# Experts' gate and up products in pairs of 512 columns, with weight rows of 4 KB

**Profiler page.** How to read it: one execution, slowest core, us unless ns; L and a number is a source line. 1 busy time by engine, 2 the same in 40 slices (tenths; PEclk the granted TensorE clock), 3 DMA queues, 4 the chain that set the end, 5 groups by cost and what they waited for, 6 DMA issues and landing times.

```text
span 2120.9 us, 24636 instructions
## 1 busy us (share of the span) xinstructions
PE 1999.7 (94%) x9771; PEld 1616.1 (76%) x9771; DVE 1562.0 (74%) x1706; ACT 1298.4 (61%) x1541; POOL 25.4 (1%) x20
## 2 busy tenths in 40 slices
PE   5999999989989999899699999999999999999997
PEld 2666689977778888677587787878878787787875
DVE  6567578745655544566598998989989898998985
ACT  5366365545644443555376776867767676776864
POOL 1000000000000000000000000000000000000000
PEclk8999999999999999899799999999999999999999
DMA  9367445544245555243298998989989898998983
GB/s 336 126 230 266 160 158 193 185 159 139 103 171 183 180 190 186 99 154 125 80 331 335 356 375 304 377 318 361 371 309 373 323 358 326 354 370 307 373 325 116
DMA packets 249881, 534.68 MB, mean 252 GB/s; under 512 B 8306, under 2 KB 44146, under 8 KB 249632
## 3 DMA queue, kind: packets, MB, share of 16 engines
q1 hardware_dynamic: 248368, 528.91, 69.5%
q0 software_dynamic: 720, 2.88, 0.4%
q10 hardware_dynamic: 672, 1.25, 0.2%
HBM read 531.93 MB, written 1.06 MB: 251 GB/s over the span
## 4 chain that ended last, share of the span: by engine, by line
PE 82%; DVE 11%; ACT 4%; issue 2%; DMA 1%; ACTq 0%; SPq 0%; DVEq 0%
PE main L486 73%; DVE wlo L1555 5%; PE X L486 4%; PE Y L486 3%; ACT whi L1205 1%; PE Y L985 1%; DMA raw<-in_ada_w 1%; ACT xn L1236 1%; DVE al L1546 1%; PE X L985 0%; DVE work L1946 0%; DVE work L1829 0%; DVE work L1841 0%; DVE xn L1530 0%; DVE work L1843 0%
## 5 line engine op out<-in xcount | busy, mean ns | idle before, releaser
L1555 DVE TENSOR_TENSOR wlo<-raw,whi 128x1024 fp32r<-128x1024 f32 x994 | 1178.2, 1231 | 256.8 <-ACT whi L1205 249.0
L1205 ACT ACTIVATE whi<-raw 128x1024 fp32r<-128x1024 f32 x994 | 995.0, 1053 | 445.4 <-PE main L486 368.2
L486 PE MATMUL main<-whi,al 128*128 128x512 f32 x1504 | 599.8, 399 | 28.6 <-DVE al L1546 7.9
L486 PE MATMUL main<-whi,ah 128*128 128x512 f32 x1504 | 590.9, 393 | 0.0
L486 PE MATMUL main<-wlo,ah 128*128 128x512 f32 x1504 | 590.3, 392 | 0.0
L486 PEld LDWEIGHTS main<-whi,al 128*128 128x128 f32 x1504 | 285.8, 190 | 90.5 <-issue 33.5
L486 PEld LDWEIGHTS main<-whi,ah 128*128 128x128 f32 x1504 | 285.3, 190 | 61.2
L486 PEld LDWEIGHTS main<-wlo,ah 128*128 128x128 f32 x1504 | 286.2, 190 | 57.4
L486 PE MATMUL main<-whi,gl 128*128 128x512 f32 x560 | 223.6, 399 | 12.8 <-DVE wlo L1555 12.8
L486 PE MATMUL main<-whi,gh 128*128 128x512 f32 x560 | 221.3, 395 | 0.0
L486 PE MATMUL main<-wlo,gh 128*128 128x512 f32 x560 | 221.2, 395 | 0.0
(11 more groups left out here) (252 smaller groups left out, 1430.1 us busy)
## 6 DMA issues: line engine op xcount, KB each, us to landing
raw<-in_moe_w SPq DMA_DIRECT2D x338, 1024.0 KB, 6.0
raw<-in_dense_w SPq DMA_DIRECT2D x42, 1024.0 KB, 5.0
raw<-in_w_in SPq DMA_DIRECT2D x40, 1024.0 KB, 5.2
raw<-in_ada_w SPq DMA_DIRECT2D x24, 1024.0 KB, 7.1
raw<-in_w_up SPq DMA_DIRECT2D x22, 1024.0 KB, 5.2
raw<-in_w_down SPq DMA_DIRECT2D x11, 1024.0 KB, 4.9
raw<-in_w_o SPq DMA_DIRECT2D x8, 1024.0 KB, 5.3
raw<-in_ple_gate_w SPq DMA_DIRECT2D x8, 1024.0 KB, 5.4
```

The costliest lines, as they stand in the source:

```text
L486: ins = nc.tensor.matmul(out, lhsT, rhs, start=start, stop=stop)
L1205: fn(whi[:, s, half], raw[:, r, half], ACT.Copy).then_inc(sem, 1)
L1555: last = V.tensor_tensor(wlo[:, s, half], raw[:, r, half], whi[:, s, half].bitcast(F32), ALU.subtract)
```

**Old kernel.**

- median of 3 runs: 2120.51 us (2117.59 to 2122.04)
- profiled execution, its time and span: 2122.64 us, span 2120.9 us
- PE (TensorE matmuls) busy: 1999.7 us, 94%
- DVE (VectorE) busy: 1562.0 us, 74%
- ACT (ScalarE) busy: 1298.4 us, 61%
- POOL (GpSimd) busy: 25.4 us, 1%
- 1350 to 1470 us, in the experts: PE, DVE, ACT busy: 118.40, 105.99, 87.30 of 120 us
- the same stretch: granted clock, DMA share, rate: 1.00, 0.94, 344 GB/s

**Task.**

```python
D_FF_2 = 3584; N_EXPERTS = 8; TOP_K = 2

def swiglu(x, w1, w3, w2):
    return (jax.nn.silu(x @ w1) * (x @ w3)) @ w2

def moe_swiglu(x, router_w, w1, w3, w2):
    xt = x.reshape(bsz * s_len, d)
    logits = (xt @ router_w).astype(jnp.float32)
    top_vals, top_idx = lax.top_k(logits, TOP_K)
    gates = jax.nn.softmax(top_vals, axis=-1)
    combine = jnp.sum(jax.nn.one_hot(top_idx, N_EXPERTS, dtype=jnp.float32)
                      * gates[..., None], axis=1).astype(x.dtype)
    out = jnp.zeros_like(xt)
    for e in range(N_EXPERTS):
        out = out + combine[:, e:e + 1] * swiglu(xt, w1[e], w3[e], w2[e])
    return out.reshape(bsz, s_len, d)
```

**Patch.** Gate and up of chunks 0 to 5 go in pairs: the four units of a product (gate, then up) have 256 rows x 1024 columns each, 4 KB a row, and each serves two PSUM banks, one for each chunk; chunk 6 stays alone, in units as before. One `turn` moves eight tiles of both chunks (four for chunk 6), and one eviction each of ScalarE and VectorE takes all of them. The numbers given to `e_result` and `keep_up` are new: more units are split before most evictions, one more before the gathered tokens' eviction. The rest `xl` is taken by VectorE, behind two more splits, and no longer by GpSimd. The DMA queue also counts up a semaphore that nothing waits for. `NF` is 7, `NP` 3, `KD` 8, `KF` 28, `UE` 42.

```diff
-        E_USES = {0: 4, 1: 4, 2: 4, 3: 4, X: 6, Y: 5}
+        NP = NF // 2
+        E_USES = {0: 4, 1: 4, 2: 4, 3: 4, X: 5, Y: 3}
         def e_at(name, n=0):
             if name in ("up", "gate"):
-                b = (2 * n + (name == "up")) % 4
-                return b, n // 2
-            return {"rows": (Y if n else X, 0), "share": (X, 1), "y": (2 + n, 3), "gather": (X, 5),
+                if n == NF - 1:
+                    return int(name == "up"), NP
+                return 2 * (name == "up") + n % 2, n // 2
+            return {"rows": (Y if n else X, 0), "share": (X, 1), "y": (2 + n, 3), "gather": (X, 4),
                     "turn": (X, 2 + n // 2) if n % 2 else (Y, 1 + n // 2)}[name]
+
+        def hidden_unit(n, name):
+            return 8 * NP + 2 * (name == "up") if n == NF - 1 else 8 * (n // 2) + 4 * (name == "up")
         def e_count(i, name, n=0):
...
                     pe.wait_ge(lo_ready, it * (2 * UE) + (n + 1))
                     return parts(n, kc, width)
-                def hidden(s, name, n):
-                    o = take(name, n)
-                    for kh in range(2):
-                        w = eunit(s + kh, 4, 512)
-                        for k in range(4):
-                            kk = 4 * kh + k
-                            last = mm3(o[:, :], (xh[:, kk, :], xl[:, kk, :]), cut(w, slice(None), k), kk == 0, kk == KD - 1)
+                def hidden(name, p):
+
+                    ns = range(2 * p, min(2 * p + 2, NF))
+                    kc = 8 // (2 * len(ns))
+                    os = [take(name, n) for n in ns]
+                    s = hidden_unit(2 * p, name)
+                    for q in range(KD // kc):
+                        w = eunit(s + q, kc, 512 * len(ns))
+                        for j, o in enumerate(os):
+                            for k in range(kc):
+                                kk = kc * q + k
+                                last = mm3(o[:, :], (xh[:, kk, :], xl[:, kk, :]),
+                                           cut(w, slice(None), k, slice(j * 512, (j + 1) * 512)), kk == 0, kk == KD - 1)
+                            if kk == KD - 1:
+                                full(last, name, ns[j])
                         free_units()
-                    full(last, name, n)
-
-                def turn(n):
-
-                    b, count = e_count(i, "up", n)
-                    pe.wait_ge(e_drained[b], count)
-                    o = take("turn", n)
-                    for c in range(4):
-                        last = tr(o[:, c * P:(c + 1) * P], hm[:, n % 2, c * P:(c + 1) * P], ident)
-                    full(last, "turn", n)
+
+                def turn(p):
+
+                    ns = range(2 * p, min(2 * p + 2, NF))
+                    for n in ns:
+                        b, count = e_count(i, "up", n)
+                        pe.wait_ge(e_drained[b], count)
+                    o = take("turn", p)
+                    for n in ns:
+                        for c in range(4):
+                            at = 4 * (n % 2) + c
+                            last = tr(o[:, at * P:(at + 1) * P], hm[:, n % 2, c * P:(c + 1) * P], ident)
+                    full(last, "turn", p)
                 pe.wait_ge(e_xgl, i + 1)
-                for n in range(NF):
-                    hidden(4 * n, "gate", n)
-                    if n == 0:
+                for p in range(NP + 1):
+                    hidden("gate", p)
+                    if p == 0:
                         pe.wait_ge(e_drained[2], i * E_USES[2] + 1)
                         pe.wait_ge(e_drained[3], i * E_USES[3] + 1)
...
                             last = tr(o[:, tt * P:(tt + 1) * P], pshare[:, tt, :], ident)
                         full(last, "share")
                     else:
-                        turn(n - 1)
-                    hidden(4 * n + 2, "up", n)
+                        turn(p - 1)
+                    hidden("up", p)
                 ys = [take("y", 0), take("y", 1)]
                 for t in range(KF // 2):
                     w = eunit(4 * NF + t, 2, D)
-                    if t % 2 == 0:
-                        b, count = e_count(i, "turn", t // 2)
+                    if t % 4 == 0:
+                        b, count = e_count(i, "turn", t // 4)
                         pe.wait_ge(e_drained[b], count)
                     for n in range(2):
                         for k in range(2):
...
                             full(last, "y", n)
                     free_units()
                     if t == 1:
-                        turn(NF - 1)
+                        turn(NP)
                     if t == 5:
                         pe.wait_ge(e_pick, i + 2)
                         take("gather")
...
             def expert_unit(e, s):
-                if s < 4 * NF:
+                if s < 8 * NP:
+                    w = a["moe_w1_2" if s % 8 < 4 else "moe_w3_2"][0]
+                    src = w[e, (s % 4) * 256:(s % 4 + 1) * 256, (s // 8) * D:(s // 8 + 1) * D]
+                elif s < 4 * NF:
                     w = a["moe_w1_2" if s % 4 < 2 else "moe_w3_2"][0]
                     src = w[e, (s % 2) * 512:(s % 2 + 1) * 512, (s // 4) * 512:(s // 4 + 1) * 512]
                 else:
...
             for s in range(2):
                 n = NU + s
                 sp.wait_ge(lo_ready, split_no[units[n - RAW]] + 1)
-                sp.dma_start(slot(n, 4, 512), expert_unit(0, s)).then_inc(raw_loaded[n % RAW], 16)
+                sp.dma_start(slot(n, 2, D), expert_unit(0, s)).then_inc(raw_loaded[n % RAW], 16)
             def pair_units(it, first):
...
                         e = (it * 2 + 2) % EXPERTS
                     n = NU + pos
                     sp.wait_ge(lo_ready, it * (2 * UE) + (NS + pos - RAW + 1))
+                    sp.sem_inc(unit_turn, 1)
                     src = expert_unit(e, pos % UE)
                     sp.dma_start(slot(n, src.shape[1], src.shape[2]), src).then_inc(raw_loaded[n % RAW], 16)
...
             rows = bass.AP(tensor=rel_dram.tensor, offset=rel_dram.offset, ap=[[1, P], [RELV, HEADS], [1, S]])
             pool.dma_start(relrev, rows).then_inc(loaded["relrev"], 16)
             pool.dma_start(consts[:, C_GE:], a["shape_consts"][:, C_GE:]).then_inc(loaded["consts"], 16)
-
-            def gathered_lo(i):
-
-                pool.wait_ge(e_xgh, i + 1)
-                nc.gpsimd.tensor_tensor(xl, xg, xh.bitcast(F32), ALU.subtract).then_inc(e_xgl, 1)
-
-            def passes(first):
-                if first == 0:
-                    for i in range(EXPERTS):
-                        gathered_lo(i + 1)
-                else:
-                    with pool.Fori(first // 2, (first + EXPERTS) // 2) as it:
-                        for odd in range(2):
-                            gathered_lo(it * 2 + (odd + 1))
-
-            passes(0)
-            pool.wait_ge(flag_ready, 1)
-            over = pool.value_load(flag[0:1, 0:1], min_val=0, max_val=1)
-            with pool.If(over == 1):
-                passes(EXPERTS)
         def wait_h(eng, m, tt):
...
                     act.wait_ge(e_filled[b], count)
                     return bank[b], e_drained[b]
-                def turned_h(n, c):
-                    o, _ = e_result("turn", n, c)
-                    fn(eh[:, 4 * n:4 * n + 4, :], o[:, 0:512].rearrange("p (c t) -> p c t", c=4), ACT.Copy).then_inc(e_hi, 1)
+                def turned_h(p, c):
+                    o, _ = e_result("turn", p, c)
+                    n = min(8, KF - 8 * p)
+                    fn(eh[:, 8 * p:8 * p + n, :], o[:, 0:n * P].rearrange("p (c t) -> p c t", c=n), ACT.Copy).then_inc(e_hi, 1)
                 for n in range(NF):
-                    o, free = e_result("gate", n, 4 * n + 2)
+                    c = hidden_unit(n, "up") + 1
+                    o, free = e_result("gate", n, c)
+                    if n > 1:
+                        b, count = e_count(i, "up", n - 2)
+                        act.wait_ge(e_drained[b], count)
                     fn(sA[:, n % 2, :], o[:, :], ACT.Silu).then_inc(free, 1)
-                    if n:
-                        turned_h(n - 1, 4 * n + 2)
-                turned_h(NF - 1, 4 * NF + 2)
-                e_result("gather", 0, 4 * NF + 6)
+                    if n > 1 and (n % 2 or n == NF - 1):
+                        turned_h((n - 2) // 2, c)
+                turned_h(NP, 4 * NF + 3)
+                e_result("gather", 0, 4 * NF + 7)
                 gathered_hi(i + 1)
                 for n in range(2):
                     o, free = e_result("y", n, UE)
...
                                 cols("ffn_g", KD, KD)[:, :, None].broadcast_to([P, KD, P]), ALU.mult).then_inc(e_xg, 1)
                 dve.wait_ge(e_xg, i + 1)
+            def gathered_lo(i):
+
+                dve.wait_ge(e_xgh, i + 1)
+                V.tensor_tensor(xl, xg, xh.bitcast(F32), ALU.subtract).then_inc(e_xgl, 1)
+
             def expert_split(it, pos):
                 s = NS + pos
```

(35 more changed lines are left out.)

**Estimate beforehand.** TensorE was taken as the limit in the experts' stage, VectorE next. 2120.5 - 16 (hole) + 1.5 (bursts) gave about 2106 us; 2107 us was expected, range 2100 to 2122.

**After the run.** About level: a run takes 0.33% less time than it did.

| | before | after |
|---|---|---|
| median (runs) | 2121.28 us (6) | 2113.19 us (6), 2111.55 to 2115.27 |
| ratio, 95% interval | | 0.9967 [0.9954, 0.998] |
| profiled execution, span | 2120.9 us | 2111.2 us |
| DVE, ACT, POOL busy | 1562.0, 1298.4, 25.4 us | 1552.2, 1292.5, 5.9 us |
| packets; rate over the span | 249881; 252 GB/s | 200220; 253 GB/s |

The account below looks back on a forecast made before the run.

Parts of the forecast that it names:

- a hole behind the gather: TensorE's weight loads stand 2.04 us per expert after the gather; one more unit split ahead closes it: 8 x 2.0 = 16 us.
- the price of the bursts: In the experts, evictions now come bunched on ScalarE, then a 1.23 us subtraction; allowed 1 to 2 us in all.
- the tally of the forecast: Count at the eviction bursts: the unit behind one is split just as TensorE wants it; 1 to 2 us allowed.
- off the path: In each expert, `xl` moves from GpSimd (2.44 us) to VectorE, about 1.2 us, said not to bear on the time.
- The way to a slower kernel: Unit layout slows each expert's 288 matmuls by about 7 ns, 16 us; with missed split deadlines, near 2126 us; slower 0.11.

**Why the direction was right and the size was not.**

The forecast was 2107 us, faster; the kernel took 2113.19 us, ratio 0.9967 [0.9954, 0.998].

**The main cause of the gain was foreseen.** The kernel is faster because a hole behind the gather of the next expert's tokens is gone. In the kernel before, TensorE stood there in every expert, since ScalarE and VectorE waited for the gather in program order with a unit slot that came free as the gather began. With one more unit split before the eviction and nothing else changed, the kernel took 2108.62 us against 2122.54 (ratio 0.9939), and the time from gather to gather fell from 127.73 to 125.89 us. Eight experts times 1.84 us are 14.7 us, where the forecast took the 2.04 us for which TensorE's weight loads waited, 16 us in all. TensorE loses about 0.2 us less than its weight loads wait, so the term was a little large.

**The step that failed is the price of the bursts.** The forecast allowed 1 to 2 us in all for evictions that now come two Silu and a double copy at a time. With one more unit split before the gathered tokens' eviction and the `xl` on VectorE, but without the pairs, the kernel took 2107.69 us (ratio 0.9936), where the whole change took 2113.19 (0.9967): 5.5 us by the medians, 6.6 by the ratios. The traces put 3.7 us of it inside the experts: (126.20 - 125.87) x 7 = 2.3 us in the seven periods, and 1.4 us in the first expert (from its first unit at 1050.13 us to its gather at 1154.23, 104.10 us, against 1049.61 to 1152.33, 102.72 us, without the pairs). The two profiled executions differ by 0.5 us more before the experts and by 2.0 us behind the last gather. There, in a stretch of 5 us shortly behind the last product, the granted clock was 0.51 with the whole change (about the lower of its two levels, 1.2 GHz) and 1.00 (2.4 GHz) without the pairs. TensorE had been busy for 10.6 and 10.1 of the 18.5 us ahead of it. But the clock was 0.50 in the same place with one more unit split and nothing else, so the pairs are not needed for it. These 2 us are not put down to the pairs, and how much of the 5.5 us between the medians is of this kind is open.

What the tally of the forecast left out was the supply. It reckoned only ScalarE, VectorE and TensorE, with the raw units always there. But a raw slot is loaded again only when its unit is split, so splits that are held up by a burst of evictions send their loads off late and bunched. Between 1230 and 1950 us the middle eight tenths of the loads were issued 2.50 to 3.41 us apart without the pairs and 2.27 to 3.73 us apart with them. ScalarE's waits for expert weights rose from 3.2 us in the kernel before to 51.3 us, the landing from 5.8 to 7.1 us. Most of that was absorbed. What was not stopped TensorE's weight loads in the experts seven times: three times at the third turn, which has only the 24 matmuls of the single seventh chunk ahead of it (2.9 us, at most 1.2), and four times at a `wlo` (1.7 us). Without the pairs neither wait occurs. Where no such wait falls, an expert takes 125.85 to 125.91 us with the pairs and 125.87 without, so the larger turns and evictions cost TensorE nothing by themselves.

With units of 2 KB rows ScalarE's waits for transfers were still 37.8 us and the time 2112.39 us, so the size of the rows is not the main cause. With the products evicted one unit earlier, TensorE's waits at the turns went from 2.9 to 0.2 us and those for split weights from 1.7 to 5.0 us. That the pairs' order of work bunches the splits fits all of this, but it is argued and not separated from the new numbers of splits. Nor is it separated from the semaphore that the DMA queue now counts up: in every run with the pairs the median load was issued 0.09 us after the `wlo` that frees its slot, and in every run without them 0.03 us after. How the 3.7 us divide stays open.

**One cause was called off the path and was on it.** The forecast took the move of `xl` from GpSimd to VectorE as 1.2 us of harmless work. With that move alone the kernel took 2112.48 us against 2122.13 (ratio 0.9954). GpSimd's 2.44 us lay beside VectorE's first split behind the gather, and a piece that takes 1.22 us took 2.61. Of the 1.86 us of an expert's hole, 1.29 went with this move and the last 0.57 when the split came earlier as well. The total was hardly touched by the mistake, since either remedy acts on the same hole and the earlier split closes it by itself: with both and no pairs the kernel took 2107.69 us, with the one unit more alone 2108.62.

The Trainium skill, page SBUF — State Buffer, section "SBUF: two separate sides", states that VectorE and GpSimd share one pair of ports as an exclusive lock, held for a whole instruction by the one that starts first, and that a VectorE operation with two SBUF inputs also needs it against a GpSimd operation that reads SBUF. The trace agrees: both subtractions have two SBUF inputs, and the piece that began 1.54 us before GpSimd's end took 2.61 us, so it ended 1.07 us behind GpSimd's. With one more unit split before the gather and GpSimd's `xl` kept, the piece began 0.75 us before GpSimd's end and took 1.84 us, so it ended 1.09 us behind it.

**The way to a slower kernel did not come.** The fear was that the slower pace of the last product (233 ns a matmul: the 96 behind the gather begin in 22.35 us) belonged to units of 256 rows x 1024 columns. Gate and up took such units and kept 21.78 / 96 = 227 ns, as 10.91 / 48 before. The slower pace goes with the last product's own operands or order, not with that layout; which of them was not tried.

**What to carry to other kernels.**

Where two engines evict and prepare in one program order, let them prepare all that has a free slot before they wait for a result; here that one number gave 0.6%. When work bunches, follow it round the ring to the transfers: a buffer that is emptied late is also filled late. And where a GpSimd subtraction can fall beside a VectorE one, both on SBUF tensors and 128x1024 in size, count VectorE's as up to 1.4 us longer; it costs time only if something waits for it.

**What the hardware showed that was not expected.**

- A VectorE subtraction of 128x1024 takes 1.22 us; beside GpSimd's 2.44 us subtraction of the same size it took 2.61 us with 1.54 us of GpSimd's to go, and 1.84 us with 0.75 to go. With GpSimd's gone, none of 478 was over 1.23 us.
- Matmuls of 512 columns at a granted clock of 1.00 run every 227 ns in gate and up with rows of 2 KB or 4 KB, and every 233 ns in the last product.
- Half as many packets for the paired units made nothing faster: 1 MB landed in 7.1 us with 4 KB rows and in 6.8 us with 2 KB rows in the same order of work.
